# RQK weights loaded a chunk sooner, two v_out buffers, packed weights and constants, more zero products

**Profile.** One profiled execution on the slowest core, in us unless ns is written; L12 is line 12 of the kernel. 1 busy time (PEld: TensorE's weight loads), 2 busy tenths in 40 slices (PEclk: granted clock), 3 DMA queues, 4 the chain that ended last, 5 costly groups with the idle time before them and its releaser, 6 DMA issues.

```text
span 616.6 us, 8359 instructions; the slowest of 8 cores (608.9 to 616.6 us)
## 1 busy us (share of the span) xinstructions
PE 600.3 (97%) x3284; PEld 489.1 (79%) x3284; DVE 313.1 (51%) x612; ACT 283.0 (46%) x451; POOL 18.5 (3%) x30
## 2 busy tenths in 40 slices
PE   7999999999999999999988999999999999999995
PEld 4888888788778778778867887878888888888884
DVE  4884333332532443443247854777865555555424
ACT  4776333443434344343337543338844444555322
POOL 0000000000000000000000000210000000000000
PEclk8999999999999999999997999999999999999999
DMA  7962131113131131220496942489666566555101
GB/s 212 324 204 90 69 128 68 37 52 104 53 100 55 52 103 51 77 78 18 137 333 213 272 123 69 137 233 313 205 204 206 204 205 200 172 191 179 77 0 68
DMA packets 56501, 86.61 MB, mean 140 GB/s; under 512 B 7824, under 2 KB 37264, under 8 KB 56336
## 3 DMA queue, kind: packets, MB, share of 16 engines
q1 hardware_dynamic: 53824, 86.04, 43.8%
q10 hardware_dynamic: 2640, 0.06, 0.3%
HBM read 79.25 MB, written 6.83 MB: 140 GB/s over the span
## 4 chain that ended last, share of the span: by engine, by line
PE 92%; DMA 3%; ACT 1%; DVE 1%; issue 1%; SPq 0%; POOLq 0%; POOL 0%; ACTq 0%; DVEq 0%
PE ps L450 75%; PE ps L490 6%; PE ps L457 2%; DMA raw_rqk<-in_w_in 2%; PE ps L527 2%; PE ps L511 1%; DMA raw<-in_w_in 1%; PE ps L695 1%; PE ps L806 1%; PE ps L652 1%; PE ps L516 1%; ACT ring L850 1%; PE ps L712 1%; PE ps L551 1%; PE ps L536 1%
## 5 line engine op out<-in xcount | busy, mean ns | idle before, releaser
L450 PE MATMUL ps<-ring,hT 128*128 128x512 f32 x672 | 167.8, 400 | 0.0
L450 PEld LDWEIGHTS ps<-ring,hT 128*128 128x128 f32 x672 | 122.5, 188 | 35.4 <-issue 8.8
L450 PE MATMUL ps<-ring,h2T 128*128 128x512 f32 x528 | 124.7, 392 | 0.3 <-DVE h2T L1571 0.3
L450 PEld LDWEIGHTS ps<-ring,h2T 128*128 128x128 f32 x528 | 98.2, 188 | 20.5 <-DVE h2T L1571 0.5
L450 PE MATMUL ps<-ring,hT_own 128*128 128x512 f32 x288 | 72.2, 406 | 3.1 <-DVE ring L1321 3.0
L850 ACT ACTIVATE ring<-raw,gain_cols 128x512 fp32r<-128x512 f32 x104 | 67.1, 717 | 5.0 <-DMA raw<-in_w_in 4.9
L450 PEld LDWEIGHTS ps<-ring,hT_own 128*128 128x128 f32 x288 | 54.5, 194 | 16.6 <-issue 3.0
L1248 DVE SCALAR_TENSOR_TENSOR ring<-raw,gain_cols,ring 128x512 fp32r<-128x512 f32 x96 | 65.6, 747 | 1.2 <-ACT ring L850 1.0
L450 PE MATMUL ps<-down_w,aT 128*128 128x512 f32 x264 | 62.1, 390 | 0.0
L450 PEld LDWEIGHTS ps<-down_w,aT 128*128 128x128 f32 x264 | 49.4, 188 | 10.7 <-DVE aT L1607 0.5
L450 PE MATMUL ps<-ret_w,hT 128*128 128x256 f32 x336 | 45.4, 290 | 4.3 <-ACT v_out L850 4.0
(11 more groups left out here) (193 smaller groups left out, 638.5 us busy)
## 6 DMA issues: line engine op xcount, KB each, us to landing
down_raw<-in_w_down SPq DMA_DIRECT2D x11, 1024.0 KB, 8.3
raw<-in_w_gate SPq DMA_DIRECT2D x20, 512.0 KB, 5.0
raw<-in_w_up SPq DMA_DIRECT2D x20, 512.0 KB, 6.6
xin<-in_x SPq DMA_DIRECT2D x16, 512.0 KB, 3.9
xT<-in_xT SPq DMA_DIRECT2D x14, 512.0 KB, 3.8
raw<-in_w_in SPq DMA_DIRECT2D x4, 1024.0 KB, 11.2
raw<-in_w_out SPq DMA_DIRECT2D x4, 1024.0 KB, 5.6
v_rows<-v_out SPq DMA_DIRECT2D x10, 256.0 KB, 2.3
```

The source lines that it names most:

```text
L450: last = nc.tensor.matmul(dst, stationary(s, k), moving(m, k), start=start and k == ks[0] and n == 0, stop=stop and k == ks[-1] and n == 2)
```

**Timings so far.**

| what | us |
|---|---|
| time, median of 3 (lowest to highest) | 621.05 (619.83 to 622.32) |
| time of the profiled execution | 618.44 |
| its span, slowest core (core 1), granted clock 0.987 | 616.6 |
| spans of cores 2, 4, 7 | 615.8, 616.2, 616.2 |
| spans of cores 0, 3, 5, 6 | 609.7, 609.7, 608.9, 608.9 |
| TensorE busy, core 1 | 600.3 (97%) |
| VectorE busy, core 1 | 313.1 (51%) |
| ScalarE busy, core 1 | 283.0 (46%) |
| core 1, 0 to 8 us: TensorE busy, granted clock | 5.35, 1.00 |
| core 1, 8 to 16 us: TensorE busy, granted clock | 6.38, 0.61 |
| core 1, 320 to 330 us: TensorE busy, granted clock | 6.04, 0.69 |
| core 5, 320 to 330 us: TensorE busy, granted clock | 10.00, 1.00 |

**Reference program.**

```python
h = rms_norm(x, g_pre_mix)
rq, rk, rv, rg, aq, ak, av = split(h @ w_in)       # 256, 256, 512, 512, 512, 512, 512 columns
ret = retention_branch(rq, rk, rv, rg, pos)        # rotary, decayed state, group norm, silu gate
att = dilated_attention_branch(aq, ak, av, pos)    # (window, dilation) (128,1), (512,4), (2048,16)
x = x + rms_norm(concat(ret, att) @ w_out, g_post_mix)
h = rms_norm(x, g_pre_ffn)
x = x + rms_norm((silu(h @ w_gate) * (h @ w_up)) @ w_down, g_post_ffn)
# D_MODEL 1024, 8 heads in each branch, SEQ 2048, D_FF 2816
```

**Change tried.**

- The first half of RQK now goes into `raw` as soon as the near attention's probabilities are turned, in chunk i = 14; before, it waited for the retention product of chunk 14 and went over `hT`. The second half of RQK now goes over `hT` after that wait. The second half of RV goes over `xT` in chunk 14, the first half behind RQK's second.
- `v_out` has two buffers, and ScalarE waits for the store of two chunks back instead of the last one.
- The host lays all weights out so that each load is one transfer with whole lines per partition, the gate and up halves side by side; gains, positions, frequencies, retention decays and the identity are one array and one transfer on ScalarE's queue.
- Nine zero products at the start instead of six, and one more after each of the first three tiles.
- `near_out` and what lies behind it keep a fixed distance from `cosT`.

```diff
-    v_out = sb("v_out", [P, W], F32, after("probT") + 2048)
+    v_out = sb("v_out", [P, 2, W], F32, after("probT"))
...
-    raw_rqk = [raw_half("raw_rqk0", begin("hT")), raw_half("raw_rqk1", begin("xT"))]
+    raw_rqk1, raw_rv1 = raw_half("raw_rqk1", begin("hT")), raw_half("raw_rv1", begin("xT"))
...
+    same_line = begin("cosT") + 16896 - 512
+    near_out, kT, v_near, xin, xT, hrow, hT, krow, small, k_out, kd_split, probT = row(
+        same_line, ("near_out", [OWN_CHUNKS, W], F32), ...
...
+    raw_at = lambda n: 1 if n == 2 * P_RV else n % 2
+    through_raw = lambda n, at: [m for m in range(n) if m not in raw_elsewhere and raw_at(m) == at]
...
@@ def load_raw(n)
-                for at, cols, src in panel_src(n // 2, n % 2):
-                    sp.dma_start(raw_of(n)[:, :, at:at + cols], src.rearrange("(k p) n -> p k n", p=P)).then_inc(raw_signal(n)[0], 16)
+                sp.dma_start(raw_of(n)[:, :, 0:width(n // 2)], panel_src(n // 2, n % 2)).then_inc(raw_signal(n)[0], 16)
...
-            sp.dma_start(ident[:], D["ident"]).then_inc(S["consts"], 16)
             load_xT(2)
-            sp.dma_start(k_decay[:], D["k_decay"]).then_inc(S["decay_in"], 16)
...
                     if i == CHUNKS - 2:
+                        sp.wait_ge(S["pT_act"], 2 * PAIRS)
+                        sp.wait_ge(S["pT_dve"], PAIRS)
+                        load_raw(2 * P_RQK)
+                        sp.wait_ge(S["hT_lo"], CHUNKS)
+                        load_raw(2 * P_RV + 1)
                         sp.wait_ge(S["near_sum"], PAIRS)
                         sp.wait_ge(S["k_stored"], 16 * (FAR_CHUNKS - 2))
                         sp.dma_start(kT_far[:, :, 2 * P:], k_cols[:, :, 2 * P:]).then_inc(S["kfar_loaded"], 16)
-                    if i == CHUNKS - 1:
-                        load_raw(2 * P_RV)
-                        load_raw(2 * P_RV + 1)
                     sp.wait_ge(*copied(i, "v"))
-                    sp.dma_start(v_rows[c * P:(c + 1) * P, :], v_out[:]).then_inc(S["v_stored"], 16)
+                    sp.dma_start(v_rows[c * P:(c + 1) * P, :], v_out[:, i % 2]).then_inc(S["v_stored"], 16)
                 if i == CHUNKS - 2:
-                    sp.wait_ge(S["hT_lo"], CHUNKS)
+                    sp.wait_ge(S["r_done"], HIST - 1)
                     load_raw(2 * P_RQK + 1)
-                    sp.wait_ge(S["r_done"], HIST - 1)
-                    load_raw(2 * P_RQK)
+                    load_raw(2 * P_RV)
...
@@ TensorE, def first(i, p, half, bank, done)
+                    if (i, p) == (0, P_Q) and k < 3:
+                        zeros(1)
...
-            for _ in range(6):
-                nc.tensor.matmul(ps[:, 5, 0:OWN], qz[:, 0, 0, 0:P], qz[:, 0, 0, :], start=True, stop=True)
+            def zeros(n):
+
+                for _ in range(n):
+                    nc.tensor.matmul(ps[:, 5, 0:OWN], qz[:, 0, 0, 0:P], qz[:, 0, 0, :], start=True, stop=True)
+
+            zeros(9)
...
@@ ScalarE
-            act.dma_start(gain_cols[:], D["gain_cols"]).then_inc(S["gain_in"], 16)
-            act.dma_start(pos[:], D["positions"]).then_inc(S["tables"], 16)
-            act.dma_start(freq[:], D["freq"].broadcast_to([P, FREQS])).then_inc(S["tables"], 16)
+            act.dma_start(firsts[:], D["firsts"]).then_inc(S["firsts_in"], 16)
...
-                    if i > FIRST_FAR:
-                        act.wait_ge(S["v_stored"], 16 * (i - FIRST_FAR))
-                    else:
-                        act.wait_ge(S["w_lo"], 2 * P_RQK)
-                    dst = v_out[:]
+                    if i > FIRST_FAR + 1:
+                        act.wait_ge(S["v_stored"], 16 * (i - 1 - FIRST_FAR))
+                    dst = v_out[:, i % 2]
...
                 act.wait_ge(S["a_half" if b < 2 else "a_done"], HIST)
+                if b == 2:
+                    act.wait_ge(S["w_lo"], 2 * P_RV + 2)
```

More of the change, by code:

```diff
@@ L51 @@
 FAR_CHUNKS = NEAR0 // P
+FIRSTS = (2 * KT, CHUNKS, FREQS, HIST * RET_HEADS, P)
 P_Q, P_K, P_V, P_R, P_RQK, P_RV, P_GATE, P_OUT, P_FFN = 0, 1, 2, 3, 4, 5, 6, 7, 9
 PANELS = P_FFN + UNITS
+PANEL_NAMES = {P_Q: "q_tiles", P_K: "k_tiles", P_V: "v_tiles", P_R: "r_halves", P_RQK: "rqk_halves", P_RV: "rv_halves", P_GATE: "gate_halves"}
 def turns_parts():
@@ L95, in build_program @@
     begin = lambda name: place[name][0]
-    ident, ssq, rstd, minus_half, quarter, gain_cols, stat, raw, ring0, ring1 = row(
-        (nc.sbuf_base + 31) // 32 * 32, ("ident", [P], F32), ("ssq", [CHUNKS], F32), ("rstd", [CHUNKS], F32), ("minus_half", [CHUNKS], F32),
-        ("quarter", [1], F32), ("gain_cols", [2, KT], F32), ("stat", [12, 16], F32), ("raw", [2, KT // 2, 512], F32),
+    firsts, ssq, rstd, minus_half, quarter, stat, raw, ring0, ring1 = row(
+        (nc.sbuf_base + 31) // 32 * 32, ("firsts", [sum(FIRSTS)], F32), ("ssq", [CHUNKS], F32), ("rstd", [CHUNKS], F32), ("minus_half", [CHUNKS], F32),
+        ("quarter", [1], F32), ("stat", [12, 16], F32), ("raw", [2, KT // 2, 512], F32),
@@ L101, in build_program @@
         ("ring0", [2, KT, 512], F32R), ("ring1", [2, KT, 512], F32R))
-    (ret_w, hT_own, cosT, sinT, freq, pos, posf, k_decay, qz, head_cols, q_decay, far_mask, pair_mask, near_out, kT, v_near, xin, xT, hrow, hT, krow,
-     small, k_out, kd_split, probT) = row(
+    (ret_w, hT_own, cosT, sinT, posf, qz, head_cols, q_decay, far_mask, pair_mask) = row(
         after("ring1"), ("ret_w", [2, KT, RQK], F32R), ("hT_own", [2, KT, OWN], F32R), ("cosT", [CHUNKS, 2 * FREQS], F32),
[L106 to L109, removed]
+        ("sinT", [CHUNKS, 2 * FREQS], F32), ("posf", [CHUNKS], F32), ("qz", [HEADS // 2, 2, OWN], F32),
+        ("head_cols", [4 * RET_DV], F32), ("q_decay", [OWN_CHUNKS, RET_HEADS], F32), ("far_mask", [FAR], F32), ("pair_mask", [2], F32))
@@ L110, in build_program @@
+    same_line = begin("cosT") + 16896 - 512
+    near_out, kT, v_near, xin, xT, hrow, hT, krow, small, k_out, kd_split, probT = row(
+        same_line, ("near_out", [OWN_CHUNKS, W], F32), ("kT", [HEADS // 2, NEAR], F32), ("v_near", [NEAR_CHUNKS, W], F32),
         ("xin", [2, DM], F32), ("xT", [2, KT, P], F32), ("hrow", [2, DM], F32R), ("hT", [2, 2, KT, P], F32R), ("krow", [W], F32), ("small", [3, RQK], F32),
         ("k_out", [HEADS // 2, P], F32), ("kd_split", [2, RQK], F32R), ("probT", [2, NEAR_CHUNKS, P], F32))
+    starts = [sum(FIRSTS[:n]) for n in range(len(FIRSTS) + 1)]
@@ L112, in build_program @@
+    gain_cols, pos, freq, k_decay, ident = (firsts[:, b:e] for b, e in zip(starts, starts[1:]))
+    gain_cols = gain_cols.rearrange("p (g k) -> p g k", k=KT)
+    pos = pos.bitcast(I32)
+    k_decay = k_decay.rearrange("p (c h) -> p c h", h=RET_HEADS)
     qrow = sb("qrow", [P, OWN_CHUNKS, W], F32, begin("hrow"))
@@ L156, in build_program @@
     raw_up = [raw_half("raw_up0", begin("down_raw")), raw_half("raw_up1", begin("down_raw") + 8192)]
-    raw_elsewhere = {P_K: raw_k, P_V: raw_v, P_RQK: raw_rqk, P_FFN + 1: raw_up}
+    raw_elsewhere = {2 * p + half: pair[half] for p, pair in ((P_K, raw_k), (P_V, raw_v), (P_FFN + 1, raw_up)) for half in range(2)}
+    raw_elsewhere.update({2 * P_RQK + 1: raw_rqk1, 2 * P_RV + 1: raw_rv1})
     PIECE = {P_Q: 1, P_K: 2, P_V: 2}
-    sem_names = """consts post_in gain_in warm half_hi half_lo tables decay_in pool_step angles_done tables_done dve_step act_step
+    sem_names = """firsts_in post_in warm half_hi half_lo pool_step angles_done tables_done dve_step act_step
         x_sum x_mean x_root hT_hi hT_lo
@@ L176, in build_program @@
     tiles_loaded = {p: [nc.alloc_semaphore(f"tiles_loaded_{p}_{n}") for n in range(KT // PIECE[p])] for p in PIECE}
-    raw_loaded = {p: [nc.alloc_semaphore(f"raw_loaded_{p}_{i}") for i in range(2)] for p in [None] + [p for p in raw_elsewhere if p not in PIECE]}
+    raw_loaded = {n: nc.alloc_semaphore(f"raw_loaded{n}") for n in [0, 1] + [n for n in raw_elsewhere if n // 2 not in PIECE]}
     down_loaded = [nc.alloc_semaphore(f"down_loaded{i}") for i in range(2)]
@@ L216, in panel_src @@
     def panel_src(p, half):
-        rows = slice(half * DM // 2, (half + 1) * DM // 2)
         if p < P_OUT:
[L219 to L224, removed]
+            return D[PANEL_NAMES[p]][half]
+        return D["out_halves"][2 * (p - P_OUT) + half] if p < P_FFN else D["ffn_halves"][2 * (p - P_FFN) + half]
+    raw_at = lambda n: 1 if n == 2 * P_RV else n % 2
+    through_raw = lambda n, at: [m for m in range(n) if m not in raw_elsewhere and raw_at(m) == at]
     def raw_of(n):
-        return raw_elsewhere[n // 2][n % 2] if n // 2 in raw_elsewhere else raw[:, n % 2]
+        return raw_elsewhere[n] if n in raw_elsewhere else raw[:, raw_at(n)]
     def raw_signal(n):
[L231 to L234, removed]
+        if n in raw_elsewhere:
+            return raw_loaded[n], 16
+        return raw_loaded[raw_at(n)], 16 * sum(m // 2 not in PIECE for m in through_raw(n + 1, raw_at(n)))
     def tile_done(p, k):
@@ L242, in raw_former @@
     def raw_former(n):
```

(74 more changed lines are left out.)

**Forecast.** TensorE, busy for 97% of the span, was taken as the bound. 6.3 us at the end of the projections and 1.5 us net in the opening sum to 7.8 us, giving 613.2 us, 8 in 10 between 609.5 and 616.8.

**After the run.** Run time went down by 1.2%.

The kernel after takes 612.53 us, the median of its runs, beside 620.55 us for the kernel before on the same chips: a ratio of 0.9884, with a 95% interval of 0.9864 to 0.9904. That is 8.0 us less. Its profiled execution took 612.43 us. (Executions that fell into a slower clock of a whole die, such as one of 668.5 us, are left out of every ratio.)

The account below looks back on a forecast made before the run.

Parts of the forecast that it names:

- main step: End of the projections: RQK's first half, issued a chunk earlier, lets the copy of v_out come in time; 6.3 us go.
- smaller terms: Beside the projections' end: the opening 1.5 us net; packed weights and constants nothing; double v_out only a wait off the path.
- 6.3 were forecast: End of the projections, slowest core: 3.96 us idle for v_out plus 2.35 us clock loss in 24 ret_w products.
- the second buffer, to which the forecast gave nothing: Double v_out: said only to remove a wait of ScalarE that is off the path.
- The other half lands by 318: RQK's half still leaving at about 307: if it lands by 318, v_out's copy comes in time and 6.3 us go.
- The opening gives 1.5 us: First products: nine zero products and three in between hold the clock; estimated gain 1.5 us net.
- The price in the forecast: Opening: nine zero products end near 9.2, after the first weights are ready at 8.45, and eat part of the gain.
- The cores that already miss both stalls span 608.9 to 609.7 us, which agrees: Cores without the losses at the projections' end and in the opening; their spans were taken to support the 7.8 us sum.
- the first stall: End of the projections: TensorE idles 3.96 us for the copy of v_out, then loses 2.35 us to the clock.
- Packed weights give nothing, since behind the opening TensorE hardly waits for a transfer: All weight and constant loads: larger pieces, but given no gain because TensorE hardly waits for a transfer behind the opening.

**Why the prediction was right.**

The prediction was 613.2 us, and 612.53 were measured. Its main step holds: weights that ScalarE needed ahead of the copy of V came too late, and TensorE stood still for that copy. The smaller terms were off and nearly cancelled, so that the total came out so close is in part luck.

**The main cause.** Before the change the first half of the RQK weights left at 307.39 us and took 12.66 us on the slowest core. ScalarE, which has to split both halves before it copies V into `v_out`, stood still for it; TensorE idled 3.96 us on the slowest core and then ran 24 products in 5.24 us that now take 3.03. The change issues this half about 15 us sooner, at 291.85. The wait is gone on all eight cores, and the slowest core gets 3.96 + 2.21 = 6.2 us, where 6.3 were forecast. The proof is in two runs: with the loads put back in their old order and all the rest of the change kept, the kernel took 619.2 us, a ratio of 0.9993 to the kernel before, with waits of 3.2 to 3.8 us for v_out on four cores; with the new order alone put into the kernel before, no core waited, and the ratio was 0.9948 (0.9929 to 0.9967). That kernel has one v_out, so the second buffer, to which the forecast gave nothing, is not needed for this.

**The clock.** TensorE was granted 0.69 over 320 to 330 us on core 1, which had idled 3.96 us, and 1.00 on core 5, which had not; it now has 1.00. The Trainium skill's page "TensorE: Matmul & The Clock Gate", section "What's actually happening", has two levels, 1.2 and 2.4 GHz, the lower one by default and after a stretch of idling. The trace agrees on the levels: in the opening of core 1 before, 9 products of 512 columns took 4.21 us, one start every 0.43 us behind the first, at a granted 0.50, and at 1.00 such products start every 0.23 us.

**"The other half lands by 318."** It lands at 313.9 us, 8.1 us after its issue. The forecast named no reason for this, and the packed layout is not the one: the stall also stayed away with weights in 2 KB rows, where this half took up to 10.5 us. Before, SyncE issued four loads of 1 MB within 7.2 us here (302.55 to 309.74), and now two (305.74 and 306.11). That this is what makes it land sooner is likely, not shown: in the old order the late half took 12.2 to 12.7 us on cores 1, 2, 4 and 7, but only 8.8 to 9.8 on the four others.

**"The opening gives 1.5 us."** That the extra zero products hold the clock is shown, the size is not. In the five traced kernels that have them all 40 cores were granted 1.00 from 8 to 16 us; in the three with six zero products 20 of 24 were not (0.57 to 0.87). With six zero products again and the rest of the change kept, TensorE idled 4.56 us on one core, its clock fell to 0.59 and the kernel took 614.73 us, a difference that the intervals do not separate. The price in the forecast had a wrong reason: it let nine zero products end near 9.2 us, by scaling twelve records in 5.35 us. In fact 18 records took 5.90 to 6.81 us, since only the first 9 to 13 start 0.43 us apart and the rest 0.22. On core 1 the first weights were ready at 6.84 us and the first product on them began at 7.65, so the zero products held it up by 0.8 us; on the seven other cores they ended before the first weights were ready. On core 1 the first gather starts 3.3 us sooner, at 70.41 us instead of 73.72. But the time is that of the slowest core, and this is now core 5, whose weights come late: 72.86, a gain of 0.9 us.

**"The cores that already miss both stalls span 608.9 to 609.7 us, which agrees."** These four, cores 0, 3, 5 and 6, missed the first stall only (1.1 us of it at most). In the opening they idled 2.3 to 3.7 us in all for their first weights, and two of them were granted 0.79 and 0.82 from 8 to 16 us. So this check of the sum agreed by chance.

**"Packed weights give nothing, since behind the opening TensorE hardly waits for a transfer."** True of the profile before, and no longer true after: once the stall is gone, ScalarE waits up to 3.3 us for the gate's first half, and TensorE up to 1.1 us for ret_w behind it (before, 1.8 and 0.4). With this half issued sooner the wait was gone on every core (612.03 us). With weights in 2 KB rows the kernel took 615.88 us, so the packing may be worth up to 3 us; the intervals touch.

**What was left out.** The forecast did not speak of the fixed distance from the other buffers. It moves hT by 64 bytes against the weight rings, and 48 products of the ring and hT take 10.90 us instead of 11.19, while 24 of ret_w and hT take 2.87 instead of 2.74. From the first gather to the last ret_w products the first kind takes 137.6 us instead of 139.8 and the second 35.1 instead of 33.9; in all it is 1.2 us less, and it went away when the 64 bytes were put back. Against it the far products take 5.5 us instead of 4.8, from a cause that was not found.

**The sum.** On the slowest cores of the two traces: 6.2 for the stall and its clock, 1.3 for the pace, 0.9 for the opening, less 1.4 in the far part (0.7 in the far products, 0.5 in the own rows' products with RV and the gate, 0.2 around a wait for ret_w); 7.0, of 6.9 us of span. The forecast's 7.8 were 6.3 and 1.5.

Not settled: why the effects do not add up. In the time, which is that of the slowest core, the order alone gives 0.5%, the rest alone nothing that can be measured, both together 1.2%. In the mean span of the eight cores, over all runs behind the ratios, the order alone gives 2.8 us, the rest alone 1.8 and both 6.6; so the rest does help, and the slowest core hides it, but 2 us are still not accounted for. Part of it is that a core that gets earlier to a load that does not come earlier only waits longer, as the waits for v_out and ret_w show. Chance in the opening is another part, since there is one trace of each kernel: between kernels that are alike there the first gather of the slowest core moved by 2.5 us (73.72 before, 76.21 with the new order alone) and by 2.8 us (72.46 with the old order put back, 75.30 with the 64 bytes put back). The 0.9 us of the opening above is smaller than that.

**What to carry to other kernels.**

- Look for an in-order engine that stands still for one load ahead of a short copy that others need. Sending the load one step sooner, into memory that is free by then, removed 4 us of idle time and another 2 us at the lower clock on the slowest core.
- When a stall goes, the same engines arrive sooner at the next load. Look which transfer stands behind it in the queue; here the gate's first half was the next limit.
- With eight cores take the gain from the slowest core after the change, not from the core that was slowest before. And compare the mean span of the cores as well: with the old order put back the time was that of the kernel before, yet the mean was 1.8 us lower.

**What the runs showed of the hardware.**

- Moving hT and the buffers around it by 64 bytes in their partitions, with the same shapes and a granted clock of 1.00, changed 48 products of 512 columns from 233 to 227 ns each (11.19 and 10.90 us), and 24 of 256 columns the other way, from 114 to 120 ns. Other products, of 80 columns, went from 4.80 to 5.5 us for 128 somewhere between the kernel before and the kernel after, and neither the new order of the loads nor these 64 bytes did it. Why is not known.
- Zero products at the start are slow only at first: 12 records took 4.3 to 5.5 us before, and 18 records 5.9 to 6.8 us after, with starts 0.43 us apart and then 0.22.
- More of them kept the clock through the waits for the first weights: 1.00 from 8 to 16 us on all 40 cores traced with nine and three more, and below it on 20 of 24 traced with six. It can still be lost after that: two of the 40, which waited 2.0 and 2.4 us near 16 us, were granted 0.79 from 16 to 24 us.
- A transfer of 1 MB took 7.8 to 9.2 us to land on the eight cores when one more of 1 MB came behind it. In the old order, with four such loads issued within about 7 us, the second of them took 11.6 to 12.7 us on cores 1, 2, 4 and 7 and 7.8 to 10.2 on the four others, in 2 KB or in 8 KB pieces alike. Core 1 moved 311 GB/s from 308 to 320 us before. The Trainium skill's page "DMA: Bandwidth & Descriptors", section "Where 436 GB/s comes from", puts the limit of a core's share of memory near 358 GB/s. That stretch lies below it; core 5 after moved 367 GB/s from 293 to 299 us, stores included, so the measured rate can lie slightly above the page's figure.
